# Token mixes in place in three operand pairs, projection order r, w, a, k, g, v, chunk prologue inside v, and 32x32 blocks in one inversion level

### What is the reference?

```python
xs = h[:, :, None, :] + (prev - h)[:, :, None, :] * x_mix      # six mixes: r, k, v, w, a, g
rkv = jnp.einsum('bsnd,nde->bsne', xs[:, :, :3], w_rkv)        # three 2048x2048 projections
w_log = -jax.nn.softplus(-(w0 + jnp.tanh(xw @ w1) @ w2)) - 0.5 # w1: 2048x96, w2: 96x2048
decay = jnp.exp(-jnp.exp(w_log))
a = jax.nn.sigmoid(a0 + (xa @ a1) @ a2)                        # a1: 2048x96
g = jax.nn.sigmoid(xg @ g1) @ g2                               # g1: 2048x256
kk = heads(k * k_k); kk = kk / max(|kk|, 1e-12)
k = k * (1.0 + (a - 1.0) * k_a)
# per head: S_t = S_{t-1} diag(decay_t) + (S_{t-1} a_t) b_t^T + v_t k_t^T ; y_t = S_t r_t
y = rwkv7_recurrence(r, decay, k, v, -kk, kk * a)
# normalise y per head, add the bonus sum(r*k*r_k) * v, multiply by g, project with w_o
```

### Which lines change?

- A third operand pair `CHL` is added. Each mix is computed in the upper half of its own operand pair (`AF[:, 16:32]`, `BF[:, 16:32]`, or the same place of `CHL`) instead of a shared buffer; its low part then overwrites it.
- The projections run in the order r, w, a, k, g, v. Beside each tile of r the w and a mixes are made, beside each tile of k the g and v mixes. The k mix is made in groups of four tiles between the weight splits of w and a.
- The scaling of the residual stream by `final_norm` (`x_final`) moves from beside r to beside v.
- The v projection is unrolled, and the prologue of chunk 0 is placed between its tiles on all engines. Its up-projection uses a small copy of the weights of its own (`UPH`, `UPL`), and two PSUM banks outside the projection's.
- In the inversion, level 4 multiplies and copies only the 32x32 blocks that change, and the transpose after it takes only the 64x64 corner that level 5 reads.

The core of the diff:

```diff
 PHASES = [
     ("in_q", 24, False), ("in_l", 8, False), ("in_r", 1, False), ("in_u", 8, False), ("in_g", 8, False), ("in_h", 4, False),
     ("in_s", 4, False), ("out", 16, False), ("xk", 4, False), ("xq", 4, False), ("xv", 4, False), ("xo", 4, True),
-    ("rw_r", 16, False), ("rw_k", 16, False), ("rw_v", 16, False), ("rw_w1", 1, False),
-    ("rw_a1", 1, False), ("rw_g1", 2, False), ("rw_up", 4, True), ("rw_o", 16, False),
...
+        CHL = at("c_pair", 144, [P, 2, KT, S], F32R)
+        CH, CL = CHL[:, 0], CHL[:, 1]
+        UPH, UPL = at("first_high", 132, [P, 2, S], F32R), at("first_low", 134, [P, 2, S], F32R)
...
-        MIXES = {"r": (0, 0, (AH, AL, AHL)), "k": (1, 1, (BH, BL, BHL)), "v": (2, 2, (AH, AL, AHL)), "w": (3, 3, (BH, BL, BHL)),
-                 "a": (4, 4, (AH, AL, AHL)), "g": (5, 5, (BH, BL, BHL))}
+            ch.after(dve.reciprocal(rstd[:, 0, :], rstd[:, 0, :]))
+
+        def x_final(dve, t):
+            dve.scalar_tensor_tensor(out=X[:, t, :], in0=X[:, t, :], scalar=col("final_norm", t), in1=rstd[:, 0, :],
+                                     op0=ALU.mult, op1=ALU.mult).then_inc(sem("x_rows"), 1)
+
+        MIXES = {"r": (0, (AH, AL, AHL), AF[:, 16:32, :]), "w": (3, (BH, BL, BHL), BF[:, 16:32, :]),
+                 "a": (4, (CH, CL, CHL), G[:, 32:48, :]), "k": (1, (AH, AL, AHL), AF[:, 16:32, :]),
+                 "g": (5, (CH, CL, CHL), G[:, 32:48, :]), "v": (2, (BH, BL, BHL), BF[:, 16:32, :])}
+
+        def made(mix, t):
+
+            return {"r": t + 1, "w": t * 2 + 17, "a": t * 2 + 18, "k": t + 49, "g": t * 2 + 65, "v": t * 2 + 66}[mix]
 
         def xs_scalar_part(act, mix, t):
-            m, c, dst = MIXES[mix]
-            if m:
-                act.wait_ge(sem("xs_done"), t + (16 * m - 15))
+            c, dst, xt = MIXES[mix]
             src = omm[:, bass.ds(t + 16 * c, 1)] if not isinstance(t, int) else omm[:, 16 * c + t:16 * c + t + 1]
-            act.activation(tile(XT, t), tile(H, t), ACT.Copy, scale=src).then_inc(sem("xs_here"), 1)
+            act.activation(tile(xt, t), tile(H, t), ACT.Copy, scale=src).then_inc(sem("xs_here"), 1)
 
         def xs_scalar_high(act, mix, t):
-            m, c, dst = MIXES[mix]
-            act.wait_ge(sem("xs_val"), t + (16 * m + 1))
-            act.activation(tile(dst[0], t), tile(XT, t), ACT.Copy).then_inc(sem("xs_hi"), 1)
+            c, dst, xt = MIXES[mix]
+            act.wait_ge(sem("xs_val"), made(mix, t))
...
-        def spill_scalar(act, name, nxt):
+            m0 = M0[name]
+            return mh + (8 * SPILL[name] - (m0 // 2 if m0 % 2 == bank else (m0 + 1) // 2))
+
+        def spill_scalar(act, mixes):
             def evac(t, n, mh, bank):
-                xs_scalar_part(act, nxt, t)
-                xs_scalar_high(act, nxt, t)
+                for mix in mixes:
+                    xs_scalar_part(act, mix, t)
+                for mix in mixes:
+                    xs_scalar_high(act, mix, t)
...
+        def small_vector(dve):
+            low = lambda name, j: split_low(dve, 2 * N0[name] + j + 4)
+            mix = lambda fn, g: fn(dve, "k", g)
+            out = lambda name: single(name, 0, lambda t, n, nh, pair, mh, bank: lora_out(dve, name)(t, n, mh, bank))
+            done = lambda name: single(name, 0, lambda t, n, nh, pair, mh, bank: lora_low(dve, name)(t, n, mh, bank))
+            mix(xs_group_adds, 0)
+            mix(xs_group_adds, 1)
+            low("rw_w1", 0)
+            mix(xs_group_low, 0)
+            out("rw_w1")
+            mix(xs_group_adds, 2)
+            mix(xs_group_low, 1)
+            low("rw_w1", 1)
+            mix(xs_group_adds, 3)
+            mix(xs_group_low, 2)
+            done("rw_w1")
+            low("rw_a1", 0)
+            out("rw_a1")
+            low("rw_a1", 1)
+            mix(xs_group_low, 3)
+            done("rw_a1")
...
+            def ahead(t):
+                if t == 0:
+                    pool.wait_ge(sem("xs_done"), 96)
+                    pool.wait_ge(sem("lora_done"), 4)
+                    for x, w in enumerate(("rwkv_w2_2", "rwkv_a2_2")):
+                        pool.dma_start(G[0:96, 2 + x, :], a[w][0][:, 0:S]).then_inc(sem("first_in"), 16)
+                    for b in range(2):
+                        pool.wait_ge(sem(f"spilled{b}"), 16 * 16)
+                    load(0)
+                    reset_u(0)
+                    reset_t(0)
+                if t == 3:
+                    keys(0)
+                if t == 5:
+                    floor(0)
+                if t == 6:
+                    decayed(0)
+                if t == 8:
+                    load_values(0)
+                    load(1)
+
+            spill_pool(pool, "rw_v", ahead)
+            for b in range(2):
+                pool.wait_ge(sem(f"spilled{b}"), 16 * 24)
+            rw_begin(pool)
...
-            up(0)
-            squares(0)
-            bonus(0)
-            for s in range(2):
-                systems(0, s)
+            for t in range(16):
+                single("rw_v", t, project(pe, "rw_v", BHL, xs_ready("v") if t == 0 else None))
+                if t == 2:
+                    up(0)
+                if t == 4:
+                    squares(0)
+                if t == 8:
+                    bonus(0)
+                    for s in range(2):
+                        systems(0, s)
+            rw_begin(pe)
...
-                            if lv < 5:
+                            if lv < 4:
                                 mm = pe.matmul(q[3 * s + 1][:, P * x:P * x + P], b["M"][:, x, :], b["U"][par][:, x, :], start=True, stop=True)
+                            elif lv == 4:
+                                for o in (0, 64):
+                                    mm = pe.matmul(q[3 * s + 1][o:o + 32, 32 * x:32 * x + 32], b["M"][o:o + 64, x, o:o + 32],
+                                                   b["U"][par][o:o + 64, x, o + 32:o + 64], start=True, stop=True)
...
-                                mm = pe.transpose(q[3 * s][:, P * x:P * x + P], b["U"][par][:, x, :], ident[:])
+                                if lv < 4:
+                                    mm = pe.transpose(q[3 * s][:, P * x:P * x + P], b["U"][par][:, x, :], ident[:])
+                                else:
+                                    mm = pe.transpose(q[3 * s][0:64, 64 * x:64 * x + 64], b["U"][par][0:64, x, 0:64], ident[0:64, 0:64])
...
+            for t in range(16):
+                def chunk(t, n, nh, pair, mh, bank):
+                    split_next(dve, n, nh, pair, False)
+                    spill_vector(dve, "rw_v", ())(t, n, mh, bank)
+                single("rw_v", t, chunk)
+                x_final(dve, t)
+                if t == 0:
+                    cleared()
+                if t == 1:
+                    dve.wait_ge(*after("rw_zero"))
+                    dve.wait_ge(*after("first_hi"))
+                    dve.tensor_tensor(UPL[0:96], G[0:96, 2:4, :], UPH[0:96].bitcast(F32), ALU.subtract).then_inc(*once("first_lo"))
+                    keys(0)
+                if t == 4:
+                    sums(0)
+                if t == 6:
+                    removed(0, unit(0))
+                if t == 7:
+                    decayed(0)
+                    weighted(0)
+                    read(0)
+                if t == 9:
+                    bonus(0)
+                    for s in range(2):
+                        systems(0, s)
+            rw_begin(dve)
...
-                        if lv < 5:
+                        if lv < 4:
                             pred(dve, RW_C[s]["U"][par], upmask[:, lv + 1, :], bank4(3 * s)).then_inc(sem("rw_u"), 1)
+                        elif lv == 4:
+                            for r in (0, 64):
+                                o = dve.tensor_copy(RW_C[s]["U"][par][r:r + 32, :, r + 32:r + 64],
+                                                    q[3 * s][r:r + 32, 0:P].rearrange("p (x n) -> p x n", x=4))
+                            o.then_inc(sem("rw_u"), 1)
...
-            for name, nxt in (("rw_r", "k"), ("rw_k", "v"), ("rw_v", "w")):
-                stream(act, name, spill_scalar(act, name, nxt), peel=2 if name == "rw_r" else 0)
-            stream(act, "rw_w1", lora_scalar(act, "rw_w1"))
-            xs_bulk(act, "a", xs_scalar_part, xs_scalar_high)
-            stream(act, "rw_a1", lora_scalar(act, "rw_a1"))
-            xs_bulk(act, "g", xs_scalar_part, xs_scalar_high)
+            stream(act, "rw_r", spill_scalar(act, ("w", "a")), peel=2)
+            small_scalar(act)
+            stream(act, "rw_k", spill_scalar(act, ("g", "v")))
```

More of the change, by code:

```diff
@@ L1580, in mix_scalar @@
             act.activation(rstd[:, 0, :], rstd[:, 1, :], ACT.Sqrt).then_inc(*once("row_std"))
-            act.activation(G[:, 34, :], q[4][:, 0:S], ACT.Sqrt, scale=1.0 / D, bias=eps[:, 0:1]).then_inc(*once("row_std1"))
+            act.wait_ge(*after("row_rec"))
+            act.activation(rstd[:, 0, :], q[4][:, 0:S], ACT.Sqrt, scale=1.0 / D, bias=eps[:, 0:1]).then_inc(*once("row_std1"))
```

(139 more changed lines are left out.)

120 lines of the change are left out of this document (64 added, 56 removed).

### Where does the old version spend its time?

How to read it: one execution, slowest core, us unless ns; L and a number is a source line. 1 busy time by engine, 2 the same in 40 slices (tenths; PEclk the granted TensorE clock), 3 DMA queues, 4 the chain that set the end, 5 groups by cost and what they waited for, 6 DMA issues and landing times.

```text
span 3475.8 us, 58491 instructions
## 1 busy us (share of the span) xinstructions
PE 3312.6 (95%) x19686; PEld 2875.8 (83%) x19686; DVE 2282.4 (66%) x3239; ACT 1572.2 (45%) x2206; POOL 345.2 (10%) x522
## 2 busy tenths in 40 slices
PE   7999999899959999999999999999999999999998
PEld 6887777788848888888888888888777888888887
DVE  6657666576674655567676666776566766767675
ACT  5543444454565565544344444444344443434343
POOL 2001031000013332120000000110011100000002
PEclk9999999899979999999999999999999999999999
DMA  6654455367730000056666666667534666666664
GB/s 186 168 145 124 124 161 161 102 190 208 211 90 16 26 25 28 10 164 184 186 183 190 185 190 186 187 173 191 158 109 124 181 191 182 188 186 191 184 191 146
DMA packets 1001151, 523.51 MB, mean 151 GB/s; under 512 B 25718, under 2 KB 996364, under 8 KB 1000524
## 3 DMA queue, kind: packets, MB, share of 16 engines
q1 hardware_dynamic: 995756, 507.99, 52.5%
q0 software_dynamic: 4464, 12.85, 1.1%
q10 hardware_dynamic: 816, 1.11, 0.1%
HBM read 513.50 MB, written 8.39 MB: 150 GB/s over the span
## 4 chain that ended last, share of the span: by engine, by line
PE 85%; DVE 7%; ACT 5%; issue 3%; DMA 0%; ACTq 0%; POOL 0%; DVEq 0%; SPq 0%; POOLq 0%; PEldq 0%
PE proj L298 47%; PE proj L300 23%; PE side L2231 2%; PE side L2256 2%; PE side L2127 1%; ACT w_high L267 1%; DVE w_low L254 1%; DVE g L308 1%; PE side L2270 1%; DVE w_low L270 1%; PE side L804 1%; DVE a_scratch L2284 1%; PE side L2111 0%; PE side L2113 0%; ACT g L2016 0%
## 5 line engine op out<-in xcount | busy, mean ns | idle before, releaser
L298 PE MATMUL proj<-b_pair,w_high 128*128 128x512 f32 x3904 | 1398.1, 402 | 32.0 <-DVE b_pair L1671 10.6
L298 PE MATMUL proj<-a_pair,w_high 128*128 128x512 f32 x3680 | 1296.3, 397 | 45.9 <-DVE a_pair L1620 13.6
L270 DVE TENSOR_TENSOR w_low<-w_raw,w_high 128x1024 fp32r<-128x1024 f32 x720 | 878.1, 1227 | 452.4 <-ACT w_high L267 448.4
L300 PE MATMUL proj<-b_pair,w_low 128*128 128x256 f32 x3904 | 1099.3, 282 | 0.0
L267 ACT ACTIVATE w_high<-w_raw 128x1024 fp32r<-128x1024 f32 x728 | 767.0, 1058 | 584.1 <-PE proj L300 579.0
L300 PE MATMUL proj<-a_pair,w_low 128*128 128x256 f32 x3680 | 1029.3, 280 | 0.0
L298 PEld LDWEIGHTS proj<-b_pair,w_high 128*128 128x128 f32 x3904 | 743.3, 190 | 219.6 <-issue 24.6
L298 PEld LDWEIGHTS proj<-a_pair,w_high 128*128 128x128 f32 x3680 | 694.6, 189 | 213.4 <-issue 29.1
L300 PEld LDWEIGHTS proj<-b_pair,w_low 128*128 128x128 f32 x3904 | 746.3, 191 | 0.2
L300 PEld LDWEIGHTS proj<-a_pair,w_low 128*128 128x128 f32 x3680 | 697.6, 190 | 0.1
L254 DVE TENSOR_TENSOR w_low<-w_raw,w_high 128x1024 fp32r<-128x1024 f32 x244 | 308.2, 1269 | 222.0 <-ACT w_high L248 216.3
(11 more groups left out here) (532 smaller groups left out, 2952.7 us busy)
## 6 DMA issues: line engine op xcount, KB each, us to landing
w_raw<-in_mlp_w_up_dram SPq DMA_DIRECT2D x256, 512.0 KB, 4.3
w_raw<-in_mlp_w_down_dram SPq DMA_DIRECT2D x256, 512.0 KB, 3.9
w_raw<-in_w_in_dram SPq DMA_DIRECT2D x112, 512.0 KB, 3.8
w_raw<-in_rwkv_w_rkv_dram SPq DMA_DIRECT2D x96, 512.0 KB, 4.4
w_raw<-in_w_kvf_dram SPq DMA_DIRECT2D x64, 512.0 KB, 4.1
w_raw<-in_w_out_dram SPq DMA_DIRECT2D x32, 512.0 KB, 3.9
w_raw<-in_rwkv_w_o_dram SPq DMA_DIRECT2D x32, 512.0 KB, 4.3
w_raw<-in_fox_w_q_dram SPq DMA_DIRECT2D x32, 512.0 KB, 3.9
```

The lines of the kernel that those rows point to most:

```text
L270: eng.tensor_tensor(wl[slot][:], raw[slot][:], wh[slot][:].bitcast(F32), ALU.subtract)\
L298: pe.matmul(ps[bank][:, :].rearrange("p (a n) -> p a n", a=2), wh[slot][:, k, :], pair[:, :, kk, :], start=kk == 0, stop=False)
L300: mm = pe.matmul(ps[bank][:, 0:S], wl[slot][:, k, :], pair[:, 0, kk, :], start=False, stop=kk == KT - 1)
```

### How fast was the old version?

| | us |
|---|---|
| median of 3 runs | 3485.47 (3484.41 to 3491.13) |
| the profiled execution, its own time | 3478.16 |
| its span in the trace | 3475.8 |
| TensorE busy | 3312.6 (95%) |
| VectorE busy | 2282.4 (66%) |
| ScalarE busy | 1572.2 (45%) |
| mean granted TensorE clock | 0.973 |
| one tile of the v projection (start of one reduction to the next, 935.51 to 941.05) | 5.54 |
| last product of the v projection ends | 966.5 |
| w, a and g projections with their mixes end | about 1019 |
| one chunk of the recurrence (start of the first product of line 2159, chunk 0 to chunk 7: 1093.62 to 1470.63, by 7) | 53.9 |

### What was predicted before the run?

TensorE was taken to set the pace up to v's last tile, then to wait on mixes and prologue. Gains of 58 and 2 us, less 7, 7, 5 and 3, leave 38; plus 10 in the inversion, 48 us: 3437 us (3415 to 3459).

### Faster or slower?

Faster: a run takes 1.4% less time than it did.

| | before | after |
|---|---|---|
| median of four runs, us | 3487.24 (3484.41 to 3491.13) | 3439.97 (3432.17 to 3442.61) |
| ratio, 95% interval | | 0.9859 (0.9844 to 0.9874) |
| span of the profiled execution, us | 3475.8 | 3440.9 |
| TensorE busy, us | 3312.6 | 3300.1 |
| VectorE busy, us | 2282.4 | 2276.5 |

The change is 47 us faster. The two profiled spans differ by only 34.9 us, because stages that the change does not touch also differ between the two traces. So the span is cut at three events that every trace has: A, the start of the reduction behind the first tile of r; B and C, the start of ScalarE's first copy of `xsa` (written from a right-hand side of the solve) in chunk 0 and in chunk 7.

The account below looks back on a forecast made before the run.

Parts of the forecast that it names:

- The stages ahead of the inversion: From v's last tile to the first inversion product: with every projection streaming, the inversion starts 58 us earlier, before give-backs.
- The load of chunk 1: Ahead of the inversion: this load also moves earlier, gaining some 2 us.
- The k mix: Made during two tiles (11.1 us) while VectorE and ScalarE also split weights; its last group comes about 7 us late.
- The second mix beside r and k: In r and k: a second mix per tile adds 0.47 + 0.42 us and hand-overs to VectorE, costing 3 us.
- The prologue inside v: In the v projection: the prologue's own products take back 7 us, VectorE lumps delaying a weight split 5 us.
- late weight splits: In the v projection: lumps of VectorE work delay a weight split, costing 5 us.
- The small blocks of level 4: In the inversion: copies of 0.73 and 0.60 us lose about half, products a little; 1.2 us per chunk, 10 us.
- The rival: In r, k, v: two mixes and two splits overfill a tile; 1.4 us each for 48 tiles, 67 us, 3500 us; slower 0.04.

### Why was the prediction right, and which of its terms were not?

The forecast was 3437 us, 48 us less; measured were 3439.97 us, 47 us less. The main cause of the measured gain is that TensorE no longer waits for the token mixes. With a third operand pair and the order r, w, a, k, g, v, the w, a, g and v mixes are made beside r and k. The kernel with the new order and pairs, small blocks and the prologue still behind v takes 363.2 us from the first tile of r to chunk 0's first right-hand side, where the kernel before with only the small blocks takes 389.2 us: 26 us of the 47. Some 21 of these 26 us lie in the projections: the waits for mixes fell from 21.4 us to 7 us. Of the rest, 1.5 us are the 5.65 us that a tile of k took in one of the two traces against 5.55 us in the other, and by estimate the remainder is in the main the clock: over w, a and g it was granted at 0.83, and TensorE was busy 28.18 us for four tiles that need 22.2 us at 5.54 us each. The other 5 us are an earlier load of chunk 1. Weaving the prologue into v gains another 7.8 us, and the small blocks gain 11 to 16 us in the traces.

- **The stages ahead of the inversion.** The forecast was that the inversion starts 58 us earlier, less 22 us given back: 36 us. Measured from the first tile of r: 29.7 us (341.99 to 312.26). The gross figure was read rightly: between the last tile of v and the last tile of g lay 49.8 us (968.79 to 1018.58) for four tiles of 5.54 us, with 21.4 us of waits for mixes, and then a prologue with TensorE at half use. Of the 6.3 us short, 6 are v and 1.7 the k mix, less 3 us not lost in r and k, as told below; 0.6 us are in the first tile of r, and 1 us is left open.
- **The load of chunk 1, expected to give 2 us.** It gave more. In the kernel before, TensorE waited 3.2 us in chunk 0's inversion behind a VectorE that waited for this load; after, it did not. With full blocks in both, this inversion took 47.14 us before and 42.00 us with the rest of the change, 5.1 us less, though the granted clock differed between the two as well.
- **The k mix, expected about 7 us late.** Nearly right. From the last tile of r to the first of k it takes 25.3 us (795.82 to 821.12) instead of three tiles' 16.6 us, so 8.7 us; 6.1 us of it are TensorE waiting for k's low parts.
- **The second mix beside r and k, expected to cost 3 us.** It cost nothing. But for the first ones the tiles of r and of k stay at 5.55 us, and TensorE is busy 83.50 of 83.50 us in k. VectorE rose to 68.38 of 83.50 us busy there, and still had the slack.
- **The prologue inside v, expected to give back 7 us for its own products and 5 us for late weight splits.** v's sixteen tiles take 101.15 us between first and last reduction, where they took 83.2 us, so 18 us and not 12. The 7 us were right: TensorE is busy 91.0 of the 101.15 us, 7.8 us more than the tiles need. The 5 us are the term that was mis-sized: TensorE stood idle 10.2 us. The step that failed was to look for the cost in late weight splits only. More than half of it was TensorE standing 6.4 us in front of chunk 0's bonus product, placed one tile too early for a VectorE that had a lump of prologue work behind each of the two tiles before (4.0 us from 963.07, 5.3 us from 971.85). With the same products one tile later v was 6.6 us shorter and the kernel took 3431.6 us, 8 us less by the medians, though the intervals of the two overlap. Weaving is worth 7.8 us in all: the inversion starts 9.9 us earlier than with the prologue behind v, and 2.1 us of that go back in chunk 0's inversion.
- **The small blocks of level 4, expected to give 1.2 us in each of eight chunks, 10 us.** The direction was right and the size and the reason were off. An undisturbed chunk behind chunk 0 is 2.1 us shorter. Chunk 0 gains next to nothing: its levels 4 and 5 took 9.13 us before, and 9.85 us in the changed kernel, where the granted clock fell in them. It stayed low into chunk 1 and fell once more at its end, and chunk 1 took 55.8 instead of 51.8 us. Timed on the kernel before, the small blocks gave 10 us (5 to 16). The forecast took the copies for the main part and the products for "a little"; it is the other way round. Of 2.14 us in chunk 2, 1.55 are smaller products and 0.68 smaller copies and transposes.
- **The rival, 1.4 us more for every tile of r, k and v.** It was to come from two mixes beside each tile. It did not happen in r and k. The tiles of v have no mix beside them now; they are 1.2 us longer on average, by the prologue.

The total fell close to the forecast because these misses cancel, which is luck: the start of the inversion fell 6.3 us short, and chunk 0's inversion gave 1 us and chunks 1 to 7 gave 4.4 us more than forecast (4.0 for 3, and 12.8 for 8.4).

### What carries over to other kernels?

When operands are made by engines beside the matmul stream, count the engine's slack per tile and put every operand for the short projections beside the long ones: here a second mix per tile cost nothing at 82% of VectorE busy, while the a and g mixes, made in one piece each, had cost 21 us of waiting. When a latency-bound prologue is woven into a stream, place each product that waits for another engine at least one tile behind that engine's last lump, and look at the waits of the in-order engine after weaving; one index here was worth 6.6 us. When a stage is cut down to small blocks, look at products and copies apart: here matmul time fell by more than copy time. And look at the granted clock where nothing else fills TensorE.

### What did the runs show of the hardware?

**With small products the clock fell at the end of chunk 0.** There the granted clock is 1.00 in both kernels with full blocks (the kernel before, and the change with level 4 as before) and 0.62 to 0.69 in all four with small blocks. In the changed kernel:

```profile
1056.50:1067.40 10.90, 9.60 (x114) 7.81 (x112) 4.43 (x12) 3.28 (x13) 3.52 (x6) 0.62 0.01 2
```

So part of this stretch ran at the lower of the two levels, 1.2 instead of 2.4 GHz. The 9.60 us of busy time are mostly products made longer by that, and do not show what came before the fall. From the end of level 3, at 1055.03 us, to the fall, at 1059.06 us, TensorE was busy 1.58 of 4.03 us: the small products were done in 0.4 us a group, and it waited for the copies between them. In the kernel before, the 4.03 us behind the end of level 3 (from 1083.14) held 2.67 us of work, and the clock did not fall. The Trainium skill (TensorE: Matmul & The Clock Gate, What's actually happening) says that "the default state is throttled, and activity releases the throttle". The rows agree, in that the clock fell where TensorE had done less. Small products and longer waits came together here; which of them it was, was not tried. In chunks 1 to 7, where work of neighbouring chunks lies between the levels, small blocks bring no more falls than full ones: 6 in 28 chunks in the four traces with small blocks, 3 in 14 in the two with full ones. There the 2.1 us are kept.

**The same stream runs at one of two paces.** A projection tile takes 5.55 or 5.65 us, for a whole phase, at a granted clock of 1.00 and with TensorE all but never waiting (busy 176.84 of 177.50 us over k and v of the kernel before, which have one pace each). The kernel before had 5.55 in r and v and 5.65 in k; the change had 5.55 in k; the kernel with the products one tile later had 5.65 in r (706.89 to 791.69 for fifteen tiles), by the same code. With level 4 alone, v had 5.65 where the kernel before had 5.55. So the pace is not set by the code of the stage; each kernel was traced once, so whether it changes between executions of one kernel is not shown. With it, and with chunks that are now and then 1.3 to 2.1 us longer, each time with a fall of the clock in them, untouched stages differ by several us: start to A lay between 702.65 and 711.98 us, and C to the end between 2002.8 and 2016.9 us in the six traces. A change worth 7 us is better read from the stage that it touches than from the whole time. What picks the pace stays open.
